# A transformer layer: half of x is taken first, TensorE runs dummy products ahead of the first modulation block, and modulation columns come from transposes

### What is the reference?

```
mod_x = silu(c)     @ w_mod + b_mod        # 6 x 1024 values for the latent tokens
mod_c = silu(c_ctx) @ w_mod + b_mod        # the same for the context tokens
sh1, sc1, g1, sh2, sc2, g2 = split(mod_x, 6)
hx = rms_norm(x,   attn_pre_norm) * (1 + sc1)  + sh1
hc = rms_norm(ctx, attn_pre_norm) * (1 + csc1) + csh1
q, k, v (two head groups) = hx @ w_in ,  hc @ w_in        # w_in is 1024 x 1536
```

### What was edited?

1. Only tiles 0 and 1 of x are squared, scaled and transposed ahead of the projection. Tiles 2 and 3 are loaded after ctx. Their squares, roots and scaling follow those of ctx, their 16 transposes stand in `project(1)`, and ScalarE modulates them while it copies them out of PSUM (`x_out`).
2. After the first small transpose TensorE runs ten products of the identity matrix with itself into an unused bank (`keep_busy`).
3. `mod_spread` of the blocks that are no gates is four transposes of `modrow`; `mod_take` sums the four strips on VectorE with a reduction, adds the bias column, and for scales applies the gain.
4. Of the constants only 160 columns (80 KB) are loaded by ScalarE at the start; the rest (484 KB) is issued by SyncE after the fourth part of w_in, and the casts that need it move behind the first `modulate`. GpSimd's small loads wait for w_mod block 2, its large ones for tiles 2 and 3 of x.

```diff
 CST = {}
 _at = 0
-for _name, _width in (("ident", P), ("cos", NT * HD), ("sin", NT * HD), ("sel", 2 * 12),
-                      ("iota", CAP), ("rev", EPG), ("half", 8), ("prev", P), ("next", P), ("before", P)):
+for _name, _width in (("ident", P), ("sel", 2 * 12), ("half", 8), ("cos", NT * HD), ("sin", NT * HD),
+                      ("iota", CAP), ("rev", EPG), ("prev", P), ("next", P), ("before", P)):
...
-            load_x(1)
             load_mod(0)
             load_mod(2)
             load_w_in(range(0, KD // 2))
+            sp.dma_start(cst[:, CST_FIRST:], cst_dram[:, CST_FIRST:CST_KEPT]).then_inc(cst_rest_in, 16)
+            sp.dma_start(cst_raw[:, :], cst_dram[:, CST_KEPT:]).then_inc(cst_rest_in, 16)
             load_mod(1)
             load_mod(3)
             load_w_in(range(KD // 2, KD))
             sp.dma_start(xin[:, NT:, :], ctx_tok[0].rearrange("(t p) d -> p t d", p=P)).then_inc(ctx_in, 16)
+            load_x(1)
             for i in range(4, NMOD):
                 load_mod(i)
...
-                        last = mm(PS[:, 7, 2 * b:2 * b + 2], modrow[:, b * P:(b + 1) * P], sel(i, 2),
-                                  start=True, stop=True)
+                        last = tr(PS[:, 7, b * P:(b + 1) * P], modrow[:, b * P:(b + 1) * P], ident)
...
+            def x_transposes(first, j, bank):
+
+                for k in (2 * j, 2 * j + 1):
+                    for n in range(2):
+                        a = k % 2 * 2 * P + n * P
+                        last = tr(PS[:, bank, a:a + P], xin[:, first + n, k * P:(k + 1) * P], ident)
+                last.then_inc(xt_done, 1)
...
+            def keep_busy(bank, count):
+
+                for _ in range(count):
+                    mm(PS[:, bank, 0:P], ident, ident, start=True, stop=True)
+
+            keep_busy(5, 10)
             pe.wait_ge(spad_ready, 2)
             pe.wait_ge(bmod_in, 16)
             mod_chunk(0)
-            x_transposes(range(KD // 2, KD))
+            pe.wait_ge(xn_ready, 2)
+            for j in (0, 1):
+                x_transposes(0, j, j)
             mod_spread(0)
+            for j in (2, 3):
+                x_transposes(0, j, j)
             mod_chunk(2)
             mod_spread(2)
-            pe.wait_ge(xtx_out, KD // 2)
-            pe.wait_ge(xta_out, KD // 2)
+            pe.wait_ge(xtx_out, 2)
+            pe.wait_ge(xta_out, 2)
             for k in range(KD // 2):
                 pe.wait_ge(w_in_in[k], 16)
                 pe.wait_ge(hTx_ready, k + 1)
@@ -570,16 +580,24 @@
                             if k == KD - 1:
                                 last.then_inc(qkv_done, 1)
                             if n == 2:
-                                if k == KD // 2:
-                                    pe.wait_ge(hTc_ready, KD)
+                                if k < KD // 2 + 3:
+                                    pe.wait_ge(xta_out, 2 + (6, 8, 4)[k - KD // 2])
                                 head_transposes(0, [k - KD // 2])
                         if n == 0:
                             ctx_transposes((0, 1, 2))
                             mod_chunk(4)
                         if n == 1:
                             ctx_transposes((3,))
+                            pe.wait_ge(xn_ready, 4)
+                            for j in (0, 1):
+                                pe.wait_ge(hTc_ready, 4 + 2 * j)
+                                x_transposes(2, j, 1 + j)
                             mod_spread(4)
                             mod_chunk(5)
+                            pe.wait_ge(hTc_ready, KD)
+                            x_transposes(2, 2, 0)
+                            pe.wait_ge(xta_out, 2 + 2)
+                            x_transposes(2, 3, 1)
                     head_transposes(0, [4, 5])
                     mod_spread(5)
                     return
...
-            act.dma_start(cst[:, :], cst_dram[:, 0:CST_KEPT]).then_inc(cst_in, 16)
-            act.dma_start(cst_raw[:, :], cst_dram[:, CST_KEPT:]).then_inc(cst_in, 16)
+            act.dma_start(cst[:, 0:CST_FIRST], cst_dram[:, 0:CST_FIRST]).then_inc(cst_in, 16)
...
+            def in_squares(done, ti, junk_row):
+
+                if done:
+                    act.wait_ge(in_sq, done)
+                fn(junk_row, xin[:, ti, :], ACT.Square, accum_out=ss[:, S_IN + ti:S_IN + ti + 1]).then_inc(in_sq, 1)
+
+            act.wait_ge(x_in[0], 16)
+            for ti in range(2):
+                in_squares(ti, ti, junk_in[:, :])
+            act.wait_ge(in_rstd, 1)
+            fn(xin[:, 1, :], xin[:, 1, :], ACT.Copy, scale=rstd[:, S_IN + 1:S_IN + 2]).then_inc(xn_ready, 1)
+            mod_row(0)
+            for j in (1, 3):
+                act.wait_ge(xt_done, j + 1)
+                fn(hT[:, 2 * j:2 * j + 2, 0:2 * P], PS[:, j, :].rearrange("p (k t) -> p k t", k=2), ACT.Copy
+                   ).then_inc(xta_out, 1)
             for i in MOD_TURN[1:]:
                 mod_row(i)
...
+            act.wait_ge(xt_done, KD // 2)
+            for n in range(NC):
+                in_squares(2 + n, NT + n, xin[:, 0, :])
+            act.wait_ge(in_rstd, 2)
             for ti in range(NT, NT + NC):
                 fn(xin[:, ti, :], xin[:, ti, :], ACT.Copy, scale=rstd[:, S_IN + ti:S_IN + ti + 1]).then_inc(xc_ready, 1)
+            act.wait_ge(x_in[1], 16)
+            for n in range(2):
+                in_squares(4 + n, 2 + n, xin[:, 0, :])
+
+            def x_out(j, bank):
+
+                act.wait_ge(xt_done, KD // 2 + j + 1)
+                for k in (2 * j, 2 * j + 1):
+                    fn(hT[:, k, 2 * P:SEQ], PS[:, bank, k % 2 * 2 * P:(k % 2 + 1) * 2 * P], ACT.Identity,
+                       bias=modcol[:, 0, 0, k:k + 1], scale=modcol[:, 1, 0, k:k + 1]).then_inc(xta_out, 1)
 
...
                     ctx_out((3,))
+                    for j, bank in enumerate((1, 2, 0, 1)):
+                        x_out(j, bank)
...
+                turned = PS[:, 7, :].rearrange("p (b g r) -> p b r g", b=4, g=4)
+                then(V_.tensor_reduce(out=modsum[:, :, :], in_=turned[:, :, 0:2, :], axis=AX.X, op=ALU.add))
+                bias = PS[:, 7, :].rearrange("p (o b r) -> p o b r", o=1, b=4)[:, :, :, BIAS_ROW + i].to_broadcast([P, 2, 4])
+                dst = modcol[:, which, :, 4 * half:4 * half + 4]
+                last = tt(dst, modsum[:, :, :].rearrange("p b w -> p w b"), bias, ALU.add)
+                if which % 2:
+                    then(last)
+                    gain = ncol[:, 8 * (which // 2) + 4 * half:8 * (which // 2) + 4 * half + 4]
+                    last = V_.scalar_tensor_tensor(out=dst, in0=dst, scalar=1.0,
+                                                   in1=gain.rearrange("p (o b) -> p o b", o=1).to_broadcast([P, 2, 4]),
+                                                   op0=ALU.add, op1=ALU.mult)
                 last.then_inc(modx_taken, 1)
...
-                    ts(hT[:, k, 0:SEQ], hT[:, k, 0:SEQ], modcol[:, 1, 0, k:k + 1], modcol[:, 0, 0, k:k + 1],
+                    ts(hT[:, k, 0:2 * P], hT[:, k, 0:2 * P], modcol[:, 1, 0, k:k + 1], modcol[:, 0, 0, k:k + 1],
                        ALU.mult, ALU.add).then_inc(hTx_ready, 1)
 
             mod_take(0)
             mod_take(2)
             dve.wait_ge(modx_taken, 2)
-            dve.wait_ge(xtx_out, KD // 2)
-            dve.wait_ge(xta_out, KD // 2)
+            dve.wait_ge(xtx_out, 2)
+            dve.wait_ge(xta_out, 2)
             modulate(range(0, KD // 2))
+            dve.wait_ge(cst_rest_in, 32)
+            raw = lambda n: cst_raw[:, (CST[n][0] - CST_KEPT):(CST[n][1] - CST_KEPT)]
+            cp(identb[:, :], ident)
+            cp(maskw[:, 0, :], raw("prev"))
+            cp(maskw[:, 1, :], raw("next"))
+            cp(beforeb[:, :], raw("before"))
+            V_.memset(onesb[:, :], 1.0).then_inc(bf_ready, 1)
...
+            dve.wait_ge(in_rstd, 3)
+            for ti in (2, 3):
+                ts(xin[:, ti, :], xin[:, ti, :], rstd[:, S_IN + ti:S_IN + ti + 1], None, ALU.mult).then_inc(xn_ready, 1)
...
             def inverse_root(n, sums, means, roots, a, b, done):
 
@@ -1683,14 +1719,17 @@
 
             for j in range(3):
                 pool.wait_ge(in_sq, 2 * j + 2)
-                inverse_root(D, ss, ms, rstd, S_IN + 2 * j, S_IN + 2 * j + 2, in_rstd)
-                if j == 1:
+                a = S_IN + (0, NT, 2)[j]
+                inverse_root(D, ss, ms, rstd, a, a + 2, in_rstd)
+                if j == 0:
+                    pool.wait_ge(wmod_in[2], 16)
                     pool.dma_start(rbias[:, 0:NG], spread(b_group[0], [P, NG])).then_inc(gain_in, 16)
                     pool.dma_start(rbias[:, NG:], spread(b_router[0], [P, NE])).then_inc(gain_in, 16)
                     pool.dma_start(sink[:, :], spread(a_sink[0], [P, 8])).then_inc(gain_in, 16)
                     pool.dma_start(gains[:, 0, :], spread(bq_norm[0], [P, HD])).then_inc(gain_in, 16)
```

(3 more changed lines are left out.)

65 lines of the change are left out of this document (12 added, 53 removed).

### What does the profiler show before the change?

One profiled execution on the slowest core, in us unless ns is written; L12 is line 12 of the kernel. 1 busy time (PEld: TensorE's weight loads), 2 busy tenths in 40 slices (PEclk: granted clock), 3 DMA queues, 4 the chain that ended last, 5 costly groups with the idle time before them and its releaser, 6 DMA issues.

```text
span 918.0 us, 11583 instructions
## 1 busy us (share of the span) xinstructions
PE 867.1 (94%) x4131; PEld 440.7 (48%) x4131; DVE 413.3 (45%) x762; ACT 252.4 (28%) x508; POOL 41.5 (5%) x70
## 2 busy tenths in 40 slices
PE   3999999899999999859999999999999999999996
PEld 1445645665666545444344434443444345434533
DVE  1116443777777513463344433443343334333435
ACT  3134222566566433221121112111211121112102
POOL 2101011000000000030000000000000000000002
PEclk9999999999999999969999999999999999999998
DMA  9985414400000270159999999999999999999993
GB/s 322 384 338 196 171 34 151 183 1 1 1 1 1 93 275 1 56 218 329 379 397 389 395 397 394 390 397 397 390 394 397 395 389 397 397 391 393 397 395 123
DMA packets 104584, 246.67 MB, mean 269 GB/s; under 512 B 5844, under 2 KB 6044, under 8 KB 104552
## 3 DMA queue, kind: packets, MB, share of 16 engines
q1 hardware_dynamic: 103712, 244.36, 70.9%
q0 software_dynamic: 528, 1.28, 0.6%
q10 hardware_dynamic: 312, 0.60, 0.2%
HBM read 244.13 MB, written 2.10 MB: 268 GB/s over the span
## 4 chain that ended last, share of the span: by engine, by line
PE 91%; DVE 4%; ACT 3%; issue 2%; DMA 1%; SPq 0%; POOL 0%; DVEq 0%; ACTq 0%
PE PS L847 24%; PE PS L905 12%; PE PS L598 6%; PE PS L739 6%; PE PS L513 5%; PE PS L691 4%; PE PS L835 4%; PE PS L816 3%; PE PS L817 3%; PE PS L836 3%; PE PS L675 3%; PE PS L463 3%; PE PS L826 2%; PE PS L656 2%; PE PS L677 1%
## 5 line engine op out<-in xcount | busy, mean ns | idle before, releaser
L847 PE MATMUL PS<-slot,xT 128*64 128x512 f32 x1024 | 226.2, 594 | 1.1 <-DVE xT L1543 1.1
L847 PEld LDWEIGHTS PS<-slot,xT 128*64 128x64 f32 x1024 | 71.8, 137 | 143.5 <-issue 143.5
L1559 DVE TENSOR_TENSOR acc<-PS,acc 128x512 f32<-128x512 f32 x128 | 80.5, 680 | 99.7 <-PE PS L836 99.7
L905 PE MATMUL PS<-slot,hidT 128*64 128x512 f32 x512 | 116.7, 598 | 0.8 <-DVE hidT L1582 0.8
L905 PEld LDWEIGHTS PS<-slot,hidT 128*64 128x64 f32 x512 | 34.1, 136 | 64.3 <-issue 63.3
L1150 ACT ACTIVATE xg<-PS 128x512 f32<-128x512 f32 x16 | 9.6, 598 | 197.0 <-PE PS L817 197.0
L1382 DVE TENSOR_REDUCE mx<-PS 128x1 f32<-128x768 f32 (+2 forms) x64 | 54.8, 856 | 15.5 <-PE PS L663 9.3
L598 PE MATMUL PS<-win,hT 128*128 128x512 f32 (+1 forms) x160 | 57.7, 511 | 0.0
L835 PE MATMUL PS<-yH,MT 128*128 128x512 f32 x136 | 57.6, 423 | 0.0
L739 PE MATMUL PS<-wout,oT 128*128 128x512 f32 x128 | 56.5, 594 | 0.8 <-ACT oT L1067 0.8
L816 PE MATMUL PS<-xhigh,M 128*128 128x512 f32 x128 | 52.7, 412 | 1.5 <-DVE M L1526 1.5
(11 more groups left out here) (223 smaller groups left out, 1019.7 us busy)
## 6 DMA issues: line engine op xcount, KB each, us to landing
slot<-in_w_gate SPq DMA_DIRECT2D x128, 512.0 KB, 11.3
slot<-in_w_up SPq DMA_DIRECT2D x128, 512.0 KB, 11.4
slot<-in_w_down SPq DMA_DIRECT2D x64, 1024.0 KB, 13.0
mslot<-in_w_mod SPq DMA_DIRECT2D x12, 2048.0 KB, 10.3
win<-in_w_in SPq DMA_DIRECT2D x8, 768.0 KB, 16.5
wout<-in_w_out SPq DMA_DIRECT2D x1, 4096.0 KB, 12.7
xin<-in_x SPq DMA_DIRECT2D x2, 1024.0 KB, 6.8
x<-in_x SPq DMA_DIRECT2D x1, 2048.0 KB, 7.7
```

The costliest lines, as they stand in the source:

```text
L847: last = mm(PS[CAP * e:CAP * (e + 1), 3 + m, :], xT[:, k, CAP * e:CAP * (e + 1)], slot[j][:, e, k % 4, :], start=(k == 0), stop=(k == KD - 1))
L905: last = mm(PS[CAP * e:CAP * (e + 1), 6 + n, :], hidT[:, f, CAP * e:CAP * (e + 1)], down_slot(4 + f // 2)[:, e, f % 2, n * 512:(n + 1) * 512],
L1559: tt(a, PS[:, (5, 6, 7, 0, 1, 5, 6, 7)[s], :], a, ALU.add).then_inc(acc_added, 1)
```

### How long did it take before?

| what | value |
|---|---|
| median of three executions | 919.82 us |
| the profiled execution, its own time | 919.75 us |
| its span in the trace | 918.0 us |
| TensorE busy | 867.1 us (94%) |
| VectorE busy | 413.3 us (45%) |
| ScalarE busy | 252.4 us (28%) |
| GpSimd busy | 41.5 us (5%) |
| DMA, mean over the span | 269 GB/s |

### Faster or slower?

Faster: a run takes 0.63% less time than it did.

The changed kernel takes 914.35 us (median of 6 runs, 913.02 to 915.41) against 920.09 us (6 runs, 919.04 to 923.63) before: a ratio of 0.9937, with a 95% interval of 0.9925 to 0.9949. The forecast was 913.0, faster, with a range from 909.5 to 917.5. The profiled execution is the longest of the six, 915.41 us with a span of 913.6 us.

The account below looks back on a forecast made before the run. TensorE's order and the order of load bytes bound the prologue. Block 1's earlier landing (-6.7), spreads (-0.7, -1.4), moved transposes (+1.75) and `x_out` (+0.3) sum to -6.75 from 919.75: 913.0 us, range 909.5 to 917.5.

Parts of the forecast that it names:

- What binds: Prologue up to the dense projection: bound by TensorE's order and by the order of load bytes at about 388 GB/s.
- Loads: Landings after the change: w_mod block 2 at 18.0 us, block 1 at 33.9, ctx 49.4 to 49.8, second x half 52.4.
- two counts: Block 1's landing reckoned by bytes removed from ahead of it (33.4 us) and by counting forward from block 2 (34.0).
- TensorE's start: Projection starts at 22.3 us, then 1.1 us of waiting for block 1, whose landing sets a 6.7 us gain.
- The sum: Whole kernel: -6.7 block 1, -0.7 and -1.4 spreads, +1.75 moved transposes, +0.3 `x_out`, in all -6.75 us.
- the charge for `x_out`: Tile 1's last bank: ScalarE's copies fit by 0.3 us, so 0.3 us charged, bounds 0 and 1.8.
- Rival A: Before the projection: clock falls while TensorE does only transposes and waits; +2.8 us, 915.8 us; chance 0.12.
- Rival B: Tail of the x chain: ctx or x lands 2 to 3 us late, delaying TensorE; +2.5, 915.5 us; chance 0.11.
- level: Tile 0's rotary work: VectorE free at 60.3 us, the copy it needs at 60.4, no slack to speak of.
- Rival C: Slower than before: ctx lands no sooner, at 57.6 us, TensorE stands 7.5 us; 920.5, up to 925; chance 0.07.
- The step that missed: Attention and experts: move as a whole; only the clock fall near 390 us may shift, worth 2 us either way.
- What would have shown it wrong: Block 1 after 36 us, first k steps' records 0.86 us apart, or over 1 us waiting for ScalarE at 60 to 80.

Follow-up runs that it names:

- e3: Changed kernel with GpSimd's large rows g1p, g2p and wr issued once w_in part 3 has landed, as before the change: 919.83 us, ratio 0.9993.
- e5: Changed kernel with the 484 KB of constants loaded behind w_mod block 1, not ahead of it: 913.61 us, ratio 0.9923.
- e11: Changed kernel with the second half of x loaded ahead of w_mod block 0, as in the kernel before: 916.81 us, ratio 0.9959.
- e0: The changed kernel run again with no edit, the yardstick for the other runs: 914.34 us, ratio 0.9934.
- e8: Changed kernel without the ten identity products ahead of w_mod block 0: 914.58 us, ratio 0.9928.
- e4: Changed kernel with the old spreads (narrow products with the selector) and VectorE's old takes: 916.48 us, ratio 0.9965.
- e2: Changed kernel with w_mod block 1's product moved behind k = 2 and block 3's into k = 3: 913.22 us, ratio 0.9923.
- e6: Kernel before the change, with only g1p, g2p and wr issued once ctx has landed: 920.87 us, ratio 1.0009.
- e1: Changed kernel with eight identity products in the wait for w_mod block 1: 914.06 us, ratio 0.9934.
- e7: Changed kernel with six identity products in the wait for the first probabilities of attention: 914.07 us, ratio 0.9936.
- e10: Changed kernel with the order of e2, four identity products ahead of the projection, six in attention and 41 around the router: 909.32 us, ratio 0.9874.
- e9: Changed kernel with 11 and 30 identity products in the two waits around the router: 911.17 us, ratio 0.9889.

### Why was the forecast right, and where it missed?

*What binds.* Right. The first dense matmul came sooner until a load held it, and the gain was read off that load. e3, e5 and e11 move bytes ahead of block 1, by +1.2, -0.5 and +1.05 MB, and the marker moves with its product by +5.09 (of which 1.70 clock), -1.32 and +2.60 us.

*Loads.* Block 2 was in use at 17.2 to 17.3 where 18.0 was forecast, 0.7 us sooner. Block 1 landed at 34.25 and, in e0, 34.5, where 33.9 was taken from two counts, 33.4 and 34.0: 0.35 to 0.6 us later. The slow stretch of loads accounts for about 0.3 of it, 1.5 us in place of the 1.2 that were reckoned. ctx at 49.7 (49.4 to 49.8) and the second half of x at 52.3 (52.4) came as reckoned.

*TensorE's start.* 21.71 for 22.3, by the earlier block 2; from its product's start to the projection 4.5 us where 1.9 + 2.5 were reckoned. The wait for block 1 was 2.04 us, not 1.1: the start sooner and the landing later add up. The first products cost nothing, as forecast, and brought 0.4 us at the marker and nothing that the median shows (e8).

*The sum.* At the marker e0 stands 6.83 us sooner, where the sum said 6.75. That the two agree so well is luck, since two misses cancel. At block 1 the gain was 6.1 to 6.3 us and not 6.7. Behind it, spreads and transposes came to a gain of 0.7 us, where the terms give 0.35 and the charge for `x_out` took 0.3 off. The mis-sized term is the spreads: six of them were worth 2.5 us (e4), 0.42 each, where 2.1 were forecast; less 1.8 us for the 16 transposes that makes the 0.7. And the charge was not due: TensorE lost 0.03 us there. Tile 1's last bank began at 75.28 in e0 for the 74.9 forecast (76.71 where the clock had fallen at 34 us).

*Rival A* (the clock falls before the projection) is not what the two profiles of the changed kernel show, but it is real: in e2, e4 and e8 the clock fell at 22 to 27 us. It came where the forecast put it, at another price: block 2's product stayed at 1.92 us in all three, so the fall costs 1.7 us and not 2 + 1.9, and where the wait for block 1 follows, next to nothing of the 1.7 us gets through (e4, e8), because that wait, 2.04 us, was longer than the 1.1 reckoned. In e2, without the wait, it costs all of it. "TensorE: Matmul & The Clock Gate" of the Trainium skill, Part 4 on PE-mode transpose, says that transposes don't count for the clock in the way that matmuls do. The runs don't settle it: the clock fell with transposed spreads (e2, e8) and with spreads by product (e4), and in e0 with transposed spreads it did not.

*Rival B* (the tail of the x chain) did not occur. VectorE was free at 60.2, as forecast (60.3), and tile 0's copy came after that: VectorE waited 2.10 us for it where the clock had fallen at 34 us, and 0.45 us in e0, close to the "level" of the forecast. *Rival C* did not occur: ctx landed 7.9 us sooner.

*The step that missed* is "Attention and experts begin on TensorE's progress and move as a whole. One thing there may change": the forecast looked for a different clock only near 390 us. In both profiles of the changed kernel the clock fell near 170 us, which the profile of before does not have, and 1.14 us of e0's 6.83 are gone by the second marker. This is most of the miss, 914.35 against 913.0.

How it weighs over all runs is seen by sorting them by mean granted clock, which says how often and how long the clock was low in each. The kernel before (the 51 executions beside e0 to e11): 919.5 us at 0.988 (mean of 26 runs), 920.4 at 0.986 (6), 921.3 at 0.984 (13), 923.7 at 0.981 (6). The changed kernel (12 executions): 913.6 (1), 913.9 (7), 915.2 (4), and none at 0.981. At equal clock the gain is 5.9 to 6.5 us. The medians differ by 5.74 us, 1.0 less than the sum. Of this 0.25 to 0.85 is missing at equal clock too. The rest comes of how the executions spread over the levels: half of those before are at 0.988, and only one of the twelve changed ones is. A median hides the other end, the six at 0.981. By means the gain is 6.2 us (920.6 to 914.3), and the mean granted clock over all executions is nearly the same, 0.9859 before and 0.9855 after. So they do not show that the changed kernel runs at a lower clock on the whole.

That the fall at 170 us costs 1.1 to 1.3 us is shown by the distances between the markers (e0). Why the clock falls after one wait and not after another of the same length, 2.04 and 2.14 us at block 1, 1.38 and 1.39 at the first scores, stays open. The rows show no difference ahead of these waits that I could name.

*What would have shown it wrong* did not happen in the changed kernel: block 1 later than 36 us, records of the first k steps 0.86 us apart, or more than 1 us of waiting for ScalarE at 60 to 80. The first did in e3, with the loss that goes with it.

### What carries over to other kernels?

When a dense part is started sooner, compute when each of its loads lands from the bytes ahead of it; the later of the two, the work's own start or the landing, sets the gain. Here the new order with the large rows left early (e3) and the late rows in the old order (e6) gained nothing in the median. Before crediting or blaming a change for a microsecond, compare executions at the same mean granted clock and mark a few fixed instructions through the program, since an idle time of 1.4 to 2.1 us ahead of dense work was followed by a fall of the clock, worth 1.1 to 1.7 us, in some executions and not in others. Where a wait brings the clock down every time, throwaway products in it are cheap: at the router's waits they gave 3.2 us, more than half of what the whole change gave. At waits where the clock fell only in some profiles (e1, e7) they gave nothing that the median shows.

### What did the runs show of the hardware that was not expected?

VectorE's fp32 `tensor_scalar` on 128x512 slowed down from 1.91 to 2.67 us for four, while GpSimd was issuing DMAs of rows (e6). The Trainium skill, "SBUF — State Buffer", section "SBUF: two separate sides", says that VectorE and GpSimd share one pair of ports, which the one that starts first holds alone for a whole instruction. Under "Who interferes with whom" it names `tensor_scalar` among the operations of VectorE that can take that pair. The 0.76 us lost here agree with it, but no run isolates the ports as the cause. A load moved in time should therefore be checked against what VectorE does in the new place, too.

The clock's falls differ from profile to profile in a way that one profile of a kernel can't show. At the router the clock was at 0.50 for about 17 us in eight profiles and for 20.5 us in four (e2, e3, e4, e7), with waits of 2.7 us ahead of it in each. The fall near 170 us stands in seven of the ten profiles that have the new order and no products there. So a repair at one wait can't be judged from its own profile: e7's gave 1.2 us at the second marker over e0 and next to nothing at the end, and repairs at all waits returned 5.0 us (e10, with a load wait removed as well), of which the router's alone give 3.2 (e9).
